# Memory attention: the two halves of the exponentials added on GpSimd ahead of the denominator's ones matmul

### Which function is being tuned?

```python
def memory_cross_attention(xq, memn, w_kv, q_g, k_g):
    B, T, _ = xq.shape
    M = memn.shape[1]
    q = rms_norm(xq.reshape(B, T, XA_HEADS, XA_HEAD_DIM), q_g)
    kv = memn @ w_kv
    k = rms_norm(kv[..., :XA_WIDTH].reshape(B, M, XA_HEADS, XA_HEAD_DIM), k_g)
    v = kv[..., XA_WIDTH:].reshape(B, M, XA_HEADS, XA_HEAD_DIM)
    s = jnp.einsum('bthd,bmhd->bhtm', q, k).astype(jnp.float32) * (XA_HEAD_DIM ** -0.5)
    p = jax.nn.softmax(s, axis=-1).astype(v.dtype)
    return jnp.einsum('bhtm,bmhd->bthd', p, v).reshape(B, T, XA_WIDTH)
...
        x = x + jnp.concatenate([mix, xa], axis=-1) @ w_out
        h2 = rms_norm(x, norm_mlp_g[layer])
        x = x + squared_relu_mlp(h2, mlp_w_up[layer], mlp_w_down[layer])
```

### What does the change do?

GpSimd adds the two halves of a unit's exponentials into one bf16 tile of 128x512. It is the tile that held the unit's squares, so the add waits for SS of its unit, and ScalarE's square of a later unit in the same buffer waits for the denominator matmul. TensorE does the two numerator matmuls first, then one ones matmul instead of two, on the sum, with a signal of its own (`pe_xden`), which the reciprocal now waits for. In `x_pool` the five squares of the norm's groups 0 and 1 are split: three pieces in steps 11 and 15, two in steps 12 and 16, each behind the add of its step.

```diff
+    def xa_es(l, j):
+        return xa_bufs(l, j)[0]
...
     def xa_PV_pe(pe, l, j):
...
-        pe.wait_ge(*hold(bd, "xLd", (l, j)))
         pe.wait_ge(*hold(bn, "xo", (l, j)))
         pe.wait_ge(*at("xE", (l, j)))
         if j == 0:
             pe.wait_ge(*at("vxa", (l, 1)))
-        acc(pe, ps[:, bd, :], [(onesb, ee[:, m, :]) for m in range(2)])
         acc(pe, ps[:, bn, :], [(vxa[:, m, h * 128:(h + 1) * 128], ee[:, m, :]) for m in range(2)]).then_inc(
             *up("pe_xPV", (l, j)))
+        pe.wait_ge(*hold(bd, "xLd", (l, j)))
+        pe.wait_ge(*at("xes", (l, j)))
+        acc(pe, ps[:, bd, :], [(onesb, xa_es(l, j))]).then_inc(*up("pe_xden", (l, j)))

     def xa_sq_act(act, l, j):
         sq, _, _ = xa_bufs(l, j)
         act.wait_ge(*at("pe_xP", (l, j)))
+        n = 2 if KINDS[l] == 2 else 3
+        if j >= n:
+            act.wait_ge(*at("pe_xden", (l, j - n)))
...
     def xa_den_act(act, l, j):
         _, rs, _ = xa_bufs(l, j)
-        act.wait_ge(*at("pe_xPV", (l, j)))
+        act.wait_ge(*at("pe_xden", (l, j)))
...
+    def xa_es_pool(pool, l, j):
+        _, _, ee = xa_bufs(l, j)
+        pool.wait_ge(*at("xE", (l, j)))
+        pool.wait_ge(*at("pe_xSS", (l, j)))
+        pool.e.tensor_tensor(xa_es(l, j), ee[:, 0, :], ee[:, 1, :], ALU.add).then_inc(*up("xes", (l, j)))
...
     def x_pool(pool, l):
-        for j in range(1, 16):
-            load_until(pool, "pe_xP", (l, j))
+        for j in range(1, 17):
+            if j < 16:
+                load_until(pool, "pe_xP", (l, j))
+            xa_es_pool(pool, l, j - 1)
             if j in (11, 15):
-                nm_sq_pool(pool, l, 1, j // 4 - 2)
+                nm_sq_pool(pool, l, 1, j // 4 - 2, nm_pool(l, 1)[:3])
+            if j in (12, 16):
+                nm_sq_pool(pool, l, 1, j // 4 - 3, nm_pool(l, 1)[3:])
...
(cv_pool)
-        for n in range(1, 32):
-            load_until(pool, "pe_glu", n - 1)
-        load_until(pool, "pe_xP", (l, 15))
+        for n in range(1, max(NCV, XAEND)):
+            j, odd = divmod(n - XA0, 2)
+            if n < 32:
+                load_until(pool, "pe_glu", n - 1)
+            if n == XA0 + 2 * 15 + 1:
+                load_until(pool, "pe_xP", (l, 15))
+            if not odd and 0 <= j - 1 < 16:
+                xa_es_pool(pool, l, j - 1)
```

### Where does the old version spend its time?

The page is one execution under the profiler, slowest core; times in us unless marked ns, Lnnn a source line. Parts: engine busy times, 40 slices in busy tenths (PEclk is TensorE's granted clock), DMA queues, the critical chain, the costliest instruction groups (busy, mean ns, idle before and its releaser), DMA issues.

```text
span 3422.0 us, 54683 instructions; the slowest of 8 cores (3415.6 to 3422.0 us)
## 1 busy us (share of the span) xinstructions
PE 3289.8 (96%) x18866; PEld 1610.3 (47%) x18866; DVE 1556.4 (45%) x2427; ACT 1777.8 (52%) x2760; POOL 832.4 (24%) x996
## 2 busy tenths in 40 slices
PE   5999999999999999999999979999999999999999
PEld 2666444444454444444445434444456654444444
DVE  4778462114567453122265563221178884621122
ACT  4877453442567454422557665224458874534422
POOL 3888120000322021000220001000058871200000
PEclk9999999999999999999999989999999999999999
DMA  6332123323241123333165503333232121232233
GB/s 148 39 50 33 25 31 53 40 37 47 35 50 14 19 26 55 38 42 39 25 99 117 115 1 53 47 39 42 38 50 38 26 32 25 32 44 37 38 38 111
DMA packets 260921, 160.04 MB, mean 47 GB/s; under 512 B 6832, under 2 KB 249776, under 8 KB 260656
## 3 DMA queue, kind: packets, MB, share of 16 engines
q0 software_dynamic: 226928, 116.24, 27.6%
q1 hardware_dynamic: 33728, 40.31, 3.8%
HBM read 255.98 MB, written 16.78 MB: 80 GB/s over the span
## 4 chain that ended last, share of the span: by engine, by line
PE 88%; DVE 5%; issue 3%; ACT 2%; DMA 1%; POOL 0%; DVEq 0%; ACTq 0%; SPq 0%; POOLq 0%
PE ps L439 84%; PE ps L545 1%; DVE scr L1358 1%; DVE hT L565 1%; PE ps L1589 1%; PE ps L1596 1%; DMA xT<-x 0%; DVE scr L1382 0%; DVE scr L2075 0%; DVE mixT L1377 0%; DVE scr L1365 0%; PE ps L1181 0%; DMA wslot<-wup 0%; PE ps L449 0%; ACT scr L2044 0%
## 5 line engine op out<-in xcount | busy, mean ns | idle before, releaser
L439 PE MATMUL ps<-hT,wslot 128*128 128x512 bf16 x6880 | 1533.8, 379 | 10.4 <-DVE scr L1382 6.5
L439 PE MATMUL ps<-mixT,wslot 128*128 128x512 bf16 (+1 forms) x4576 | 1061.8, 381 | 31.5 <-ACT mixT L2059 11.5
L439 PEld LDWEIGHTS ps<-hT,wslot 128*128 128x128 bf16 x6880 | 665.8, 98 | 794.2 <-issue 19.0
L942 DVE TENSOR_TENSOR xT<-ps,xT 128x512 f32<-128x512 f32 x512 | 354.1, 692 | 1218.3 <-PE ps L439 1216.5
L923 ACT ACTIVATE scr<-ps 128x512 f32<-128x512 f32 x512 | 305.5, 597 | 867.8 <-PE ps L439 866.3
L439 PEld LDWEIGHTS ps<-mixT,wslot 128*128 128x128 bf16 x4576 | 448.2, 98 | 574.7 <-issue 49.8
L439 PE MATMUL ps<-scr,wslot 128*128 128x512 bf16 (+1 forms) x1120 | 273.9, 370 | 0.0
L925 ACT ACTIVATE mixT<-scr 128x512 bf16<-128x512 f32 x384 | 242.4, 631 | 35.8 <-ACT scr L923 0.7
L426 POOL DMA_DIRECT2D wslot<-wdn x64 | 56.2, 878 | 788.6 <-PE ps L439 788.6
L426 POOL DMA_DIRECT2D wslot<-wup x64 | 56.5, 883 | 693.7 <-PE ps L439 693.7
L439 PEld LDWEIGHTS ps<-scr,wslot 128*128 128x128 bf16 x1120 | 109.5, 98 | 122.3
(11 more groups left out here) (170 smaller groups left out, 3340.2 us busy)
## 6 DMA issues: line engine op xcount, KB each, us to landing
wslot<-wup POOLq DMA_DIRECT2D x64, 512.0 KB, 5.9
wslot<-wdn POOLq DMA_DIRECT2D x64, 512.0 KB, 6.0
wslot<-win POOLq DMA_DIRECT2D x53, 512.0 KB, 6.1
wslot<-wout POOLq DMA_DIRECT2D x23, 512.0 KB, 6.0
xT<-x SPq DMA_DIRECT2D x8, 1024.0 KB, 22.3
wslot<-wkv POOLq DMA_DIRECT2D x16, 512.0 KB, 7.1
y<-xT SPq DMA_DIRECT2D x6, 1024.0 KB, 4.2
ud<-scr SPq DMA_DIRECT2D x8, 512.0 KB, 6.7
```

What stands on the lines that cost most here:

```text
L439: ins = pe.e.matmul(out, a, b, start=i == 0, stop=i == len(pairs) - 1)
L942: dve.e.tensor_tensor(xT[:, o, gs(g)], ps[:, mlp_bank["dn", l, hp, o, g], :], xT[:, o, gs(g)], ALU.add).then_inc(*up("dnadd", (l, hp, o, g)))
```

### How fast was the old version?

| | |
|---|---|
| fastest and slowest of 2 timed runs | 3424.16 us, 3861.0 us (median 3642.58) |
| profiled execution: time, span | 3423.58 us, 3422.0 us |
| spans of the 8 cores | 3415.6 to 3422.0 us |
| granted TensorE clock, mean of each core | 0.991 to 0.995 |
| busy: TensorE (PE), VectorE (DVE), ScalarE (ACT), GpSimd (POOL) | 96%, 45%, 52%, 24% |
| chain that ended last | PE 88%, DVE 5%, issue 3%, ACT 2% |

### What did the forecast say?

In-order TensorE, busy 96% of the span, was taken to bound the kernel. A loss of 0.5 us in each of 64 units, 32 us, took 3424 us to 3456 us, 0.9% longer; range 3438 to 3484 us.

### Did it help?

The kernel now needs 1.2% more time.

| | before | after |
|---|---|---|
| executions | 3423.5 to 3424.6 us | 3462.4 to 3464.0 us (profiled: 3469.05) |
| ratio after to before, 95% interval | | 1.0115 [1.0099, 1.013] |
| spans of the 8 cores, profiled | 3415.6 to 3422.0 us | 3457.3 to 3467.4 us |
| mean granted TensorE clock by core | 0.991 to 0.995 | 0.991 to 0.992 |
| chain that ended last: PE, ACT, GpSimd | 88%, 2%, 0% | 82%, 4%, 2% |

The kernel became 1.15% longer, 39 us. (The median over all executions after, 3573.16 us, counts disturbed ones, in which one die or both were granted a lower clock; they are left out here.)

A forecast was written before the change was run, and what follows sets the result against it.

The forecast's parts named there:

- TensorE sets the time, and one ones matmul less is worth 0.22 us: In 64 units of four layers: TensorE is busy 96% of the span; all matmuls removed would give back 14 us.
- Nothing hides the add but the two numerator matmuls, and each unit loses 0.5 us, 32 us in all: Exponential's end to next projection: 1.60 us instead of 1.10, only 0.43 us of numerator matmuls covering the add; 64 units.
- the start of GpSimd: Between the exponential's end and GpSimd's add in each unit: 0.05 us, part of the 1.60 us path.
- The split squares only move, 0.5 us in three layers: Norm squares on GpSimd: moved in time only; the later squares of group 1 can add 0.5 us in three layers.
- ScalarE's chain to the reciprocal starts later, but is done before its next square: On ScalarE in each unit: the chain starts some 0.4 us later but is done before the next square.
- No change of the clock, as the stalls are short: TensorE's clock: no change expected, because the stalls are short.
- The strongest way to over 2%: adds of 1.9 us: GpSimd's adds take 1.9 us beside VectorE's writes or weight-load issues; each unit loses 1.3 us, about 3507 us; slower: chance 0.08.
- Were the add hidden, 3410 us: If GpSimd's add were hidden altogether in the units, the kernel would take 3410 us.

### Why was the prediction right about the wait, short in its size, and wrong about the split squares?

The measured loss is 39 us (3424 to 3463 us, ratio 1.0115), and its main cause is that TensorE, which runs in program order, waits for GpSimd's add. It stands idle 41 us for it over the kernel, in nearly every unit 0.6 to 0.8 us. As successive matmuls overlap, the loss is more than the idle time: the ones matmul starts 1.27 us behind the first numerator matmul, and would start 0.43 behind it without a wait. That is 0.84 us, less 0.22 for the matmul saved. With the add made but not waited for, and the second ones matmul back, the kernel took 3431 to 3437 us instead of 3463; with the add left out for the last three units of three layers as well it took 3422 to 3424, as before; with every add done twice, TensorE's waits for it rose by 82 us and the time by about 110. The second cause, about 6 us, is that the norm's squares on GpSimd were split.

Point by point:

- *TensorE sets the time, and one ones matmul less is worth 0.22 us.* It held. With the denominator's matmul set behind half of the next projection, so that the add is hidden, a step became 0.21 us shorter than before the change.
- *Nothing hides the add but the two numerator matmuls, and each unit loses 0.5 us, 32 us in all.* The mechanism held, the size was short. A step lost 0.61 us. The mis-sized term is the start of GpSimd: 0.05 us from the exponential's end was forecast, 0.20 us measured. The add took 1.15 us for the forecast 1.1, and the signal back 0.15 for 0.23. The sum from the exponential to the next projection is 1.71 us, where 1.60 was forecast. In the convolution layer the forecast also took 0.5 us where its own rows gave 1.60 less 1.00; the unit there went from 12.50 to 13.21 us. Against that, two of the 15 steps from one numerator to the next in layer 0 changed by only -0.2 and +0.2 us, as TensorE waits for VectorE there anyway. So with the five squares put back together, which leaves the add and the matmul saved, the kernel took 3455 to 3458 us, about 34 us over the kernel before (ratio 1.0099). That this is close to the 32 of the forecast is a coincidence: the loss of a unit was larger, and fewer units paid it in full.
- *The split squares only move, 0.5 us in three layers.* This step failed. They cost about 6 us (3463 with them split, 3456 with them together). The forecast asked when the squares are needed, and not what VectorE does beside them. The second batch fell on VectorE's norm products, three of which then took 3.68 us, where they took 2.07 with GpSimd idle. TensorE waited 2.23 us ahead of the next norm's ones matmuls, and 1.34 with the squares together: 0.9 us in layer 0, which would make some 3 of the 6 us in three layers (an estimate). Here the Trainium skill, SBUF — State Buffer, section "Who interferes with whom", bears: a VectorE instruction with two inputs in SBUF contends with a GpSimd instruction that reads SBUF; one with a single such input does not, outside VectorE's modes that use two ports. The trace agrees: the products, which read two SBUF tensors, went from 0.69 us each to 1.2, while the addition of PSUM and SBUF into the residual (L896 after) took 0.69 us beside an add, the same as without one.
- *ScalarE's chain to the reciprocal starts later, but is done before its next square.* It held: the logarithm started 1.97 us after the exponential's end instead of 1.36, and the chain was done 0.4 us before the next square.
- *No change of the clock, as the stalls are short.* It held nearly everywhere: the granted clock was 1.00 from 370 to 460 us of the trace, and the mean of a core was 0.991 to 0.992, before 0.991 to 0.995. At the layer's end a wait of 2.80 us was followed by a stretch of 4 us with a granted clock of 0.63, a mix of the two levels of 2.4 and 1.2 GHz, in which two matmuls took 1.06 us instead of 0.59. But the changed kernel has hardly more of it: between 340 and 3330 us of the trace the clock stood at the lower level for 43 us, before for 41 (means of the eight cores). Between 465 and 495 us the clock fell on all eight cores after and on four of the eight before (0.89 to 0.94).

```profile
486.00:490.00 4.00, 3.36 (x10) 1.05 (x11) 2.83 (x6) 1.02 (x1) 2.23 (x3) 0.63 0.13 18
```

- *The strongest way to over 2%: adds of 1.9 us.* It did not come about; the 64 adds took 1.14 to 1.16 us.
- *Were the add hidden, 3410 us.* Not reached by the one placing that was tried, which took 3427 to 3431 us: the ones matmul four matmuls later made TensorE wait 5.8 us for a PSUM bank in the convolution layer, and the collision at the layer's end stayed.

Settled is the wait (about 34 us with the matmul that was saved). The split's cost in the presence of the adds is about 6 us, less firmly: it rests on three executions with the squares together. On the kernel before, the split alone took 3417 and 3421 us. So its cost comes only with the add, which holds GpSimd for 1.15 us and sets the squares beside VectorE's products in both batches. The lower clock is little of it: between 340 and 3330 us the lower level was granted for 43 us (mean of the eight cores) with the split and for 41 with the squares together, which at half the clock is 1 us of time at most (an estimate). About half of the split's cost is not located. Nor was it tried to hide the add in a place that leaves the convolution layer's bank free.

### What carries over to other kernels?

An operation that moves from a full engine to an idle one is free only if the in-order engine has other work between its input and its use. Count that gap from the timeline, in both directions of the hand-over: here 0.20 us to GpSimd, 1.15 of add and 0.15 back make 1.50 us. Of these, 0.23 pass on the way from ScalarE to TensorE anyway, and 0.43 were covered by matmuls; 0.84 stayed, to save 0.22. And before placing work on GpSimd, see what VectorE runs at that moment: beside products of two SBUF tensors one of the two engines was held by the other in the traces here, and the price is paid by whoever waits for that engine.

### What did the runs show of the hardware?

- In this kernel longer waits of TensorE cost more than themselves. With 0.67 us a step the granted clock stayed at 1.00 in the steps of layer 0; with 1.96 us a step it fell to 0.50 in some stretches, and 82 us more of waits came with about 110 us more time.
- GpSimd's squares (128x512, f32 in, bf16 out) took 1.01 us each alone, VectorE's products 0.69. In the changed kernel, where the products begin 0.21 us ahead of the squares, the two took turns, at 1.46 us a square and 1.23 us a product. In the kernel before, where the squares begin 3.4 us ahead, they kept their 1.01 us, and one product took 2.20 us, until the last square was done.
- GpSimd's add of two bf16 tiles of 128x512 took 1.14 to 1.16 us in all 64 places, nearly all of them beside VectorE instructions that read PSUM.
